# Meta queries of four heads packed into one unit of the first attention, and an earlier place for two sums of squares

## The diff under test

The eight units of 16 meta queries become two of 128 rows: `META_B` (pairs 4 to 7) and `META_A` (heads 0 to 3). In each, head h takes partitions 32h to 32h+31, of which 16 are meta queries (the rest are computed and not read). Their probabilities go to tiles of their own, `meta_a` and `meta_b`, and the products with the values of the meta queries become small matmuls of 16 or 32 columns; those of the other units shrink from 272 to 256 columns. A second copy of the bias, one row group for each head, is loaded by four more DMAs. There are 18 units, a column block in each of the steps 0 to 11, and the "oa" halves in steps 13 to 20 (before: 16 to 21, 23 and 25, the last exponential in step 23; now it is in step 17). The squares of heads 0 and 1 stand in steps 16 and 17, the sums of both in step 18; before, the sums were two steps behind the last exponential. In a step VectorE now adds the "oa" half before it normalizes.

```diff
-    UNITS0 = [(j, t) for j in (4, 5, 6, 7, 0, 1, 2, 3) for t in range(3)]
+    META_B, META_A = 8, -1
+    UNITS0 = ([(j, t) for j in (4, 5, 6, 7) for t in range(2)] + [(META_B, 2)] + [(0, t) for t in range(2)]
+              + [(META_A, 2)] + [(j, t) for j in (1, 2, 3) for t in range(2)])
-    BLOCK0 = {4 * j + x + (4 * j + x == 14): (name, j) for j in range(4) for x, name in enumerate(("qa", "ka", "va"))}
-    TURN_V0 = {4: 0, 8: 1, 12: 2, 22: 3}
-    ROT0 = {1: 1, 3: 2, 7: 3}
-    HALF0 = {n + (16 if n < 6 else 17 if n == 6 else 18): n for n in range(8)}
-    SUBLN0 = {25: (0, 1), 26: (2,), 28: (3,)}
+    BLOCK0 = {3 * j + x: (name, j) for j in range(4) for x, name in enumerate(("qa", "ka", "va"))}
+    TURN_V0 = {4: 0, 7: 1, 10: 2, 13: 3}
+    ROT0 = {1: 1, 3: 2, 5: 3}
+    HALF0 = {n + 13: n for n in range(8)}
+    SQUARE0 = {16: (0,), 17: (1,), 19: (2,), 21: (3,)}
+    SUBLN0 = {18: (0, 1), 20: (2,), 22: (3,)}
-    HIGH0 = {27: (0, 1), 28: (2,)}
-    SPLIT0 = 15
+    HIGH0 = {20: (0, 1), 22: (2,)}
+    SPLIT0 = 12
...
+        def meta_scores(s):
...
+            for h, (q, k) in enumerate(of):
+                for m in range(2):
+                    mm = pe.matmul(psum[32 * h:32 * h + 32, 2 * (s % 2) + m, 0:T0], q[64 * m:64 * m + 64, 0:32],
+                                   k[64 * m:64 * m + 64, 0:T0], start=True, stop=True)
...
+        def meta_values(j):
...
+            if j == META_A:
+                for h in range(4):
+                    for kt, (ka, kb) in enumerate(KT):
+                        mm = pe.matmul(o[:, META * h:META * h + META], va[0:kb - ka, kt, P * h:P * h + P],
+                                       meta_a[0:kb - ka, kt, META * h:META * h + META], start=(kt == 0), stop=(kt == 2))
+            else:
+                for g in range(2):
+                    for kt, (ka, kb) in enumerate(KT):
+                        for m in range(2):
+                            mm = pe.matmul(o[64 * m:64 * m + 64, 2 * META * g:2 * META * g + 2 * META],
+                                           vb[0:kb - ka, kt, 64 * g:64 * g + 64],
+                                           meta_b[0:kb - ka, kt, m, 2 * META * g:2 * META * g + 2 * META],
+                                           start=(kt == 0), stop=(kt == 2))
...
-                        mm = pe.matmul(o[:, 0:T0], va[0:kb - ka, kt, P * j:P * j + P], pT[0:kb - ka, j % 2, kt, 0, :],
-                                       start=(kt == 0), stop=(kt == 2))
+                        mm = pe.matmul(o[:, 0:REAL], va[0:kb - ka, kt, P * j:P * j + P],
+                                       pT[0:kb - ka, j % 2, kt, 0, META:T0], start=(kt == 0), stop=(kt == 2))
...
-            for h in SUBLN0.get(s, ()):
-                subnorm(h)
             if s in HALF0:
                 stay_ahead(("oa", HALF0[s]))
                 residual(("oa", HALF0[s]), HALF0[s], 1, T0, 0)
+            for h in SUBLN0.get(s, ()):
+                subnorm(h)
```

More of the change, by code:

```diff
@@ L263, in pv0 @@
         u = s - 3
-        return UNITS0[u][0] if 0 <= u < N0 and u % 3 == 2 else None
+        return UNITS0[u][0] if 0 <= u < N0 and UNITS0[u][1] else None
     def plan_first_stage():
@@ L346, in plan_first_stage @@
             if s in HALF0:
-                put(("oa", HALF0[s]))
+                put(("oa", HALF0[s]), *((5,) if HALF0[s] == 6 else ()))
                 half(("oa", HALF0[s]), True)
@@ L738, in program @@
     vT, head_rms, sub_sq, sub_rms = spare[:, 0:2, :], spare[:, 2:7, :], spare[:, 0:4, :], spare[:, 4:8, :]
+    meta_a = area(3 * 4 * META, 3, 4 * META)
+    meta_b = ropet.rearrange("p a b -> p (a b)")[:, 0:3 * 2 * 4 * META].rearrange("p (k m q) -> p k m q", k=3, m=2)
+    bias_meta = spare[:, 7, :]
     onehot = pT[0:BUCKETS, 0, 0, :, :].rearrange("p a b -> p (a b)")
@@ L1290, in _ @@
         pool.dma_start(bias_a, src).then_inc(bias_a_loaded, 16)
+        for h in range(A_HEADS):
+            pool.dma_start(bias_meta[32 * h:32 * h + 32, :],
+                           bass.AP(A["scratch"].tensor, h * NREL, [[1, 32], [1, T0]])).then_inc(bias_a_loaded, 16)
         def meta_bias():
@@ L1482, in _ @@
         KT = [(0, P), (P, 2 * P), (2 * P, T0)]
-        QT = [(META, META + P), (META + P, T0), (0, META)]
+        QT = [(META, META + P), (META + P, T0), (0, P)]
         pe.wait_ge(const_loaded, 16)
@@ L1513, in rotate_queries @@
             pe.matmul(o[:, 0:T0], const("rotq"), qb[:, n, :], start=True, stop=True).then_inc(psum_full, 1)
+        def meta_scores(s):
+            j = UNITS0[s][0]
+            if j == META_B:
+                pe.wait_ge(rope_done, 3 + 3)
+                of = [(qb[:, h, :], kd[:, h // 2, :]) for h in range(4)]
+            else:
+                for h in range(4):
+                    got(("qa", h))
+                    got(("ka", h))
+                of = [(qka[:, h, :], qka[:, 4 + h, :]) for h in range(4)]
+            take(("score0", s))
+            for h, (q, k) in enumerate(of):
+                for m in range(2):
+                    mm = pe.matmul(psum[32 * h:32 * h + 32, 2 * (s % 2) + m, 0:T0], q[64 * m:64 * m + 64, 0:32],
+                                   k[64 * m:64 * m + 64, 0:T0], start=True, stop=True)
+            mm.then_inc(psum_full, 1)
         def scores0(s):
             j, t = UNITS0[s]
+            if t == 2:
+                meta_scores(s)
+                return
             a, b = QT[t]
@@ L1540, in turn0 @@
             mm.then_inc(psum_full, 1)
+        def meta_values(j):
+            o = take(("pv0", j))
+            for h in range(4):
+                got(("vturn", h if j == META_A else 4))
+            got(("turn0", UNITS0.index((j, 2))))
+            if j == META_A:
+                for h in range(4):
+                    for kt, (ka, kb) in enumerate(KT):
+                        mm = pe.matmul(o[:, META * h:META * h + META], va[0:kb - ka, kt, P * h:P * h + P],
+                                       meta_a[0:kb - ka, kt, META * h:META * h + META], start=(kt == 0), stop=(kt == 2))
+            else:
+                for g in range(2):
[5 more added lines that the diff above has]
+                                           start=(kt == 0), stop=(kt == 2))
+            mm.then_inc(psum_full, 1)
         def values0(j):
+            if j in (META_A, META_B):
+                meta_values(j)
+                return
             o = take(("pv0", j))
@@ L1548, in values0 @@
                     if j < 4:
-                        mm = pe.matmul(o[:, 0:T0], va[0:kb - ka, kt, P * j:P * j + P], pT[0:kb - ka, j % 2, kt, 0, :],
-                                       start=(kt == 0), stop=(kt == 2))
+                        mm = pe.matmul(o[:, 0:REAL], va[0:kb - ka, kt, P * j:P * j + P],
+                                       pT[0:kb - ka, j % 2, kt, 0, META:T0], start=(kt == 0), stop=(kt == 2))
                     else:
                         g = 64 * ((j - 4) // 2)
-                        mm = pe.matmul(o[64 * m:64 * m + 64, 0:T0], vb[0:kb - ka, kt, g:g + 64],
-                                       pT[0:kb - ka, j % 2, kt, m, :], start=(kt == 0), stop=(kt == 2))
+                        mm = pe.matmul(o[64 * m:64 * m + 64, 0:REAL], vb[0:kb - ka, kt, g:g + 64],
+                                       pT[0:kb - ka, j % 2, kt, m, META:T0], start=(kt == 0), stop=(kt == 2))
             mm.then_inc(psum_full, 1)
@@ L2346, in exponentials, with meta_turned @@
                 act.sem_inc(act_drained, 1)
+        def meta_turned(s):
+            j = UNITS0[s][0]
+            o = full(("turn0", s))
+            o = o if j >= 4 else o.unsqueeze(1)
+            for m in range(2 if j == META_B else 1):
+                dst = meta_b[:, 0:2, m, :] if j == META_B else meta_a[:, 0:2, :]
+                act.activation(dst.rearrange("p k (h i) -> p k h i", h=4),
+                               o[:, m, 0:2 * P].rearrange("p (k h i) -> p k h i", k=2, h=4)[:, :, :, 0:META], ACT.Copy)
+            for m in range(2 if j == META_B else 1):
+                dst = meta_b[0:META, 2, m, :] if j == META_B else meta_a[0:META, 2, :]
+                ins = act.activation(dst.rearrange("p (h i) -> p h i", h=4),
+                                     o[0:META, m, 2 * P:3 * P].rearrange("p (h i) -> p h i", h=4)[:, :, 0:META], ACT.Copy)
+            ins.then_inc(act_drained, 1)
         def turned0(s):
             j, t = UNITS0[s]
+            if t == 2:
+                meta_turned(s)
+                return
             a, b = QT[t]
@@ L2362, in square_output @@
                 act.wait_ge(qk_normed, 5)
-            act.wait_ge(act_drained, uses["pv0", h]["drained"])
+            act.wait_ge(act_drained, max(uses["pv0", h]["drained"], uses["pv0", META_A]["drained"]))
             act.activation(sub_sq[:, (h + 2) % 4, :], xn[:, h, :], ACT.Square).then_inc(subsq_ready, 1)
@@ L2370, in _ @@
                 stay_ahead(("oa", HALF0[s]))
+            if s == SPLIT0:
+                act.wait_ge(psum_full, uses["va", 3]["full"])
```

(23 more changed lines are left out.)

## What the kernel has to compute

```python
def _diff_attention(q, k, v, lam, table, pos):
    def block(qb, start):
        ...
        s = jnp.einsum('bqhcd,bshcd->bhcqs', qb, k).astype(jnp.float32) * scale + bias[None, :, None]
        p = jax.nn.softmax(s, axis=-1)
        attn = p[:, :, 0] - lam * p[:, :, 1]
        return jnp.einsum('bhqs,bshv->bqhv', attn.astype(v.dtype), v)
    return _sweep(block, q)
def _gqa_dense(q, k, v):
    def block(qb, start):
        s = jnp.einsum('bqkgd,bskd->bkgqs', qb, k).astype(jnp.float32) * scale
        p = jax.nn.softmax(s, axis=-1)
        return jnp.einsum('bkgqs,bskd->bqkgd', p.astype(v.dtype), v)
    return _sweep(block, q)
def _even_mixer(...):
    qa, ka, va, qb, kb, vb = jnp.split(h @ w_in, EVEN_SPLITS, axis=-1)
    ...
    oa = _diff_attention(qa, ka, va, lam, table, pos)
    oa = _rmsnorm(oa, subln) * (1.0 - lam_init)
    ...
    ob = _gqa_dense(qb, kb, vb)
    return jnp.concatenate([oa, ob]) @ w_out
```

## Where the time went without the edit

| | before |
|---|---|
| median of three runs | 1394.64 us (1393.93 to 1395.2) |
| the profiled execution, its time | 1396.01 us |
| span of its profile | 1394.2 us |
| TensorE busy in the span | 1342.7 us (96%) |
| VectorE busy | 812.9 us (58%) |
| ScalarE busy | 570.7 us (41%) |
| granted clock, mean | 0.991 |

### One profiled run, no edit

The page is one execution under the profiler, slowest core; times in us unless marked ns, Lnnn a source line. Parts: engine busy times, 40 slices in busy tenths (PEclk is TensorE's granted clock), DMA queues, the critical chain, the costliest instruction groups (busy, mean ns, idle before and its releaser), DMA issues.

```text
span 1394.2 us, 25056 instructions
## 1 busy us (share of the span) xinstructions
PE 1342.7 (96%) x9890; PEld 1054.6 (76%) x9890; DVE 812.9 (58%) x1475; ACT 570.7 (41%) x1007; POOL 157.9 (11%) x154
## 2 busy tenths in 40 slices
PE   7899999999999999999999999997999999998897
PEld 7677899999868999999989996443448778454343
DVE  7878877677876857578766856111117766311112
ACT  4557544444675544446444732111116353111111
POOL 2000064332100532321000010000000001000000
PEclk9999999999999999999999999999999999999998
DMA  9141554444414444454443679999998259999995
GB/s 365 71 182 61 186 215 181 178 156 173 167 54 163 182 182 182 181 189 174 182 181 122 245 317 361 416 426 424 421 422 361 115 211 411 404 421 427 422 421 215
DMA packets 42440, 354.37 MB, mean 254 GB/s; under 512 B 4566, under 2 KB 10070, under 8 KB 17504
## 3 DMA queue, kind: packets, MB, share of 16 engines
q1 hardware_dynamic: 40400, 347.77, 62.4%
q0 software_dynamic: 928, 4.30, 0.8%
q10 hardware_dynamic: 1008, 0.85, 0.2%
HBM read 351.81 MB, written 1.09 MB: 253 GB/s over the span
## 4 chain that ended last, share of the span: by engine, by line
PE 82%; DMA 9%; DVE 5%; ACT 2%; issue 1%; POOL 1%; SPq 0%; DVEq 0%; ACTq 0%; POOLq 0%
PE psum L1972 17%; PE psum L1394 14%; PE psum L1396 14%; PE psum L1395 14%; DMA ring<-w_expert_dram 7%; PE psum L1951 3%; PE psum L1429 2%; DMA ring<-w_dense_dram 2%; PE psum L1464 2%; PE psum L1934 1%; PE psum L1808 1%; PE psum L1807 1%; PE psum L1809 1%; DVE weight_low L2732 1%; PE psum L1527 1%
## 5 line engine op out<-in xcount | busy, mean ns | idle before, releaser
L1394 PE MATMUL psum<-x_high,weight_low 128*128 128x256 f32 (+1 forms) x1096 | 317.4, 290 | 4.0 <-DVE arena L2797 1.9
L1395 PE MATMUL psum<-x_low,weight_high 128*128 128x256 f32 (+1 forms) x1096 | 311.2, 284 | 0.0
L1396 PE MATMUL psum<-x_high,weight_high 128*128 128x256 f32 (+1 forms) x1096 | 310.6, 283 | 0.0
L2732 DVE TENSOR_TENSOR weight_low<-ring,weight_high 128x1024 fp32r<-128x1024 f32 x196 | 247.1, 1273 | 80.1 <-ACT weight_high L2229 79.6
L2229 ACT ACTIVATE weight_high<-ring 128x1024 fp32r<-128x1024 f32 x196 | 204.9, 1055 | 129.4 <-PE psum L1396 99.3
L1394 PEld LDWEIGHTS psum<-x_high,weight_low 128*128 128x128 f32 x1096 | 205.8, 188 | 14.7 <-issue 7.3
L1396 PEld LDWEIGHTS psum<-x_high,weight_high 128*128 128x128 f32 x1096 | 206.7, 189 | 0.0
L1395 PEld LDWEIGHTS psum<-x_low,weight_high 128*128 128x128 f32 x1096 | 206.2, 188 | 0.5
L1972 PE MATMUL psum<-ring,xn 128*32 128x512 f32 (+2 forms) x800 | 142.7, 603 | 5.6 <-DMA ring<-w_expert_dram 5.5
L1394 PE MATMUL psum<-hidden_high,weight_low 128*128 128x272 f32 (+1 forms) x512 | 145.9, 285 | 0.2 <-DVE hidden_low L2936 0.2
L1396 PE MATMUL psum<-hidden_high,weight_high 128*128 128x272 f32 (+1 forms) x512 | 145.9, 285 | 0.0
(11 more groups left out here) (422 smaller groups left out, 2457.8 us busy)
## 6 DMA issues: line engine op xcount, KB each, us to landing
ring<-w_dense_dram SPq DMA_DIRECT2D x66, 2048.0 KB, 7.9
ring<-w_expert_dram SPq DMA_DIRECT2D x30, 2048.0 KB, 20.9
ring<-w_expert_dram SPq DMA_DIRECT2D x50, 1024.0 KB, 17.6
ring<-w_expert_dram SPq DMA_DIRECT2D x28, 512.0 KB, 8.9
arena<-w_expert_dram SPq DMA_DIRECT2D x14, 1024.0 KB, 19.9
ahead_a<-w_expert_dram SPq DMA_DIRECT2D x12, 1024.0 KB, 19.8
constants_sb<-w_expert_dram SPq DMA_DIRECT2D x5, 2048.0 KB, 14.5
ahead_a<-w_expert_dram SPq DMA_DIRECT2D x4, 2048.0 KB, 17.9
```

The lines of the kernel that those rows point to most:

```text
L1394: pe.matmul(o, wl[:, c % 4, cols], high, start=start, stop=False)
L1395: pe.matmul(o, wh[:, c % 4, cols], low, start=False, stop=False)
L1396: return pe.matmul(o, wh[:, c % 4, cols], high, start=False, stop=stop)
L2732: v.tensor_tensor(split_view(wl, (name, j), c), quarter_view((name, j), q), split_view(wh, (name, j), c).bitcast(F32), ALU.subtract).then_ ...
```

## On the chip

Run time stayed within half a per cent, up by 0.26%.

The changed kernel takes 1398.74 us (median of 8 runs, 1396.43 to 1400.37) beside 1394.96 us before (8 runs too): a ratio of 1.0026, 95% interval 1.0016 to 1.0037. It is slower by 3.8 us where 3.3 us less were forecast. VectorE did get less work (802.6 us in place of 812.9) and ScalarE too (565.0 in place of 570.7).

The account below looks back on a forecast made before the run. VectorE was taken to bound the stage to about 77 us, TensorE to the last scores, then VectorE's reciprocals. Terms -3.5 + 0.5 - 0.3 gave about -3.3 us: 1391.3 us, range 1386.5 to 1395.5.

Parts of the forecast that it names:

- VectorE's stretch up to the last rotated query: 40 to about 77 us, VectorE nearly full: two fewer dense meta units, 1.75 us each, take out 3.5 us.
- another term: TensorE's work: 4.5, 2.6 and 0.8 us removed, against added packed scores, transposes and small value matmuls.
- TensorE's sum of work, "close to zero": TensorE's removed and added scores, transposes and value matmuls nearly cancel, perhaps +0.5 us.
- The tail: Behind the last scores: 3 us saved on VectorE mostly lost as TensorE becomes the limit; -0.3 us in the sum.
- +0.5 and -0.3: Two terms of the sum, in us: TensorE's work +0.5, the stretch behind the last scores -0.3.
- The whole of it at full clock: The whole sum: about 3.3 us less, with everything behind the stage shifting by as much.
- "TensorE runs without a gap": Stated from 76.58 us to the last scores at 130.53, making TensorE the limit there.
- The rival that named 1397 us: Packed scores run in sequence, small value matmuls 0.2 us each: TensorE +6 us against -3.5; slower was given 0.13.

## Review

### Why the prediction was wrong

The main cause of the slower time is TensorE's clock. In the profiled execution of the changed kernel it fell to half between 112 and 132 us, for 13.6 us in all, which costs 6 to 7 us. The saving that was forecast is there in an execution whose clock stayed up, 3.0 us at the start of the next layer, and is more than eaten. It is not one execution's chance: the mean clock was 0.983 to 0.987 in all eight runs of the changed kernel, and 0.991 in the median of the kernel before. If TensorE were the limit all the time, that 0.005 of 1395 us would be 7.0 us, an estimate, and the measured time and the forecast lie 7.1 us apart. With a new idle gap of TensorE filled by dummy matmuls, which add work and save no time of their own, the kernel took 1395.1 in place of 1398.7 us. With the wait closed by order alone and the small value matmuls made wide it took 1392.3 us, 2 us less than the kernel before at the same median clock (0.991), and the most that any kernel gained.

The execution whose clock stayed up is one of the changed kernel with its four added bias loads issued later (1393.9 us); steps at full clock are read from it. Beside it the profiled execution of the changed kernel is 2.3 us behind at the gap (111.5 against 109.2 us), by a fall of the clock at 42 us and a weight tile that landed 1.5 us later; from there to the last scores it takes 6.2 us more, by the two falls; so the next layer's first block starts at 165.9 us against 157.5, and at 160.5 in the kernel before. What follows took 1.5 us less than before in this one execution of the changed kernel, so the 3.8 us rest on the medians and not on it.

- **VectorE's stretch up to the last rotated query: about right in size, in part by luck.** Forecast was 3.5 us less for two dense meta units fewer. In that execution the block behind that rotation started at 72.3 us in place of 76.6. But VectorE was not the limit of the whole stretch: before, it was busy for 6.7 of the 10 us from 60 to 70, where TensorE was busy for all 10. TensorE's waits for VectorE there fell by 1.3 us, from 2.7 to 1.4; most of the rest is TensorE's own work (30.3 us in place of 33.1), which the forecast had in another term.
- **TensorE's sum of work, "close to zero": right.** Its busy time in the whole program was 1341.3 us in that execution, 1342.7 before. The 24 small value matmuls of the differential unit take 3.4 us and those of the dense unit 1.2, 4.5 in all where 4 to 5 were forecast. The packed scores are cheaper than the 1 to 2 us forecast for each unit: 16 matmuls in 0.62 us, as much as an ordinary unit's four. The Trainium skill's page "TensorEngine Tiling (Array Packing)", section Tiling Modes, lists eight independent tiles of 64 by 32; the trace agrees.
- **The tail: right in kind, wrong in sign.** The forecast had the output projection's second half ("ob") 0.3 us sooner behind the last scores. The last scores came at 125.9 us in place of 130.5 and the first "ob" half at 143.6 in place of 146.7, so the tail grew by 1.5 us, with `keep_busy` (dummy matmuls of the kernel's own) ending just ahead of that half: TensorE is the limit at its end, as forecast. The stretch from the rotated query to the last scores gave 0.3 us. Together that is 1.2 us more, where +0.5 and -0.3 were put down; the larger gain ahead of it made up for that.
- **The whole of it at full clock: right, by terms that partly cancel.** In that execution the next layer's first block started at 157.5 us in place of 160.5: 3.0 us earlier, where the sum said 3.3. It is one execution, and its whole span is 2.2 us shorter than before.
- **The step that failed: "TensorE runs without a gap", carried over to the new order, and durations taken from a trace at full clock.** The change empties step 12 of column blocks while ScalarE and VectorE split four heads there (1.4 and 1.5 us), and the turned values of the last head keep the bank that the next value product needs until ScalarE has done the exponentials of step 13. TensorE waits 0.56 and then 1.68 us in its own middle, 2.2 us in all, and the clock that falls behind that costs more. The cause of the longer wait is shown by the order (with these values turned one step earlier it is gone), that of the shorter one is only read from the trace. The sum had no term for the clock at all. The durations that the sum took as fixed were not: a matmul of 272 columns, 0.125 us from start to start at full clock, took 0.227 us in those stretches.
- **The rival that named 1397 us had nearly the time and not the cause.** It let the packed scores run one after another and the small matmuls pay 0.2 us each; they run side by side, and 0.14 us apart.

How far the small matmuls lose clock by themselves is shown less firmly than the gap. With the gap filled, the fall that was left began under them, in both kernels profiled so; with 128 columns moved in place of 16 there was none under them in the three kernels profiled so, and in one execution with thin ones there was none either. But widening gave only 1.1 us with the gap filled (1395.1 to 1394.0) and 1.5 us without (1398.7 to 1397.2), with overlapping intervals, and with the gap filled the median of the mean clocks stayed where it was (0.989 and 0.9895). So their share is open.

The early fall at 42 us is not explained by the change's four bias loads: with them issued later the kernel took 1397.9 us, and the late weight tile that went with it in one trace did not come again. It shows in two of the seven profiled executions with the change, behind first waits of 3.08 and 1.58 us, and not in the others, nor before behind one of 1.85 us. Its cause stays open.

The Trainium skill's page "TensorE: Matmul & The Clock Gate", section "Part 1: The HAM clock gate", says of the clock that "the default state is throttled, and activity releases the throttle". Two of the three traces with the gap agree: full clock before it, half behind it, and full again further on, with TensorE at work; in the third the clock stayed up. The page also says that the point at which the clock rises at a kernel's start differs from run to run of one kernel. No run here shows that point; what differs in the ten runs of the kernel with later loads is the mean clock, 0.984 to 0.990.

### What to carry to other kernels

When a change repacks a stage that TensorE bounds, look for the step in which it leaves TensorE with nothing to do: beside the microseconds of the wait itself, count some work behind it at half clock, with a chance (here two waits of 2.2 us in all were followed by 3 us or more of loss in two of three traces). Thin matmuls alone are a suspect, not proven here. A sum of durations from a trace at full clock holds only for executions that keep that clock. Where such a gap opens, look first at the order of a bank's last reader on another engine: here that one number, on top of the wide matmuls, gave 4.9 us and added no work to TensorE.

### What was not expected of the hardware

- Behind waits of 0.56 and 1.68 us the clock was at half speed in two of the three profiled executions that had both; in the kernel before, waits of 1.85 and 1.33 us at the start of the stage (37 to 41 us) were followed by full clock. With the gap filled or closed no fall came behind it, in four of four.
- TensorE can be busy in every slice of a stretch and lose its clock: 24 float32 matmuls that load 128 by 128 weights and move 16 columns ran for 3.4 us at full clock, and in three of the four profiled executions with them a fall began under them. Moving 128 columns with the same weights takes 4.1 us.
- One program has executions with more and with less of its clock: 1393.9 us at 0.990 and 1399.5 us at 0.984 of the same kernel.
